# A routing table summed from bf16 parts in place of f32 products

**Trace summary.** One profiled execution on the slowest core, in us unless ns is written; L12 is line 12 of the kernel. 1 busy time (PEld: TensorE's weight loads), 2 busy tenths in 40 slices (PEclk: granted clock), 3 DMA queues, 4 the chain that ended last, 5 costly groups with the idle time before them and its releaser, 6 DMA issues. The chain is left out here.

```text
span 4082.3 us, 63091 instructions
## 1 busy us (share of the span) xinstructions
PE 3781.3 (93%) x21833; PEld 2448.0 (60%) x21834; DVE 1957.8 (48%) x4191; ACT 1559.3 (38%) x3427; POOL 546.0 (13%) x748
## 2 busy tenths in 40 slices
PE   6999999799899978999999799996999999599998
PEld 4667766555584534777777577773666555344444
DVE  1344333565585553111111278876333344678786
ACT  1122212355554431111111266664333222277775
POOL 0000000100170011111111001101000000322222
PEclk8999999899999998999999899997999999699999
DMA  6222121222515477556556212215221033488974
GB/s 239 77 84 74 70 91 63 87 71 85 164 77 197 157 270 292 190 179 213 185 184 204 65 50 68 66 38 152 63 87 56 26 134 123 181 305 288 323 243 103
DMA packets 227152, 573.83 MB, mean 141 GB/s; under 512 B 28154, under 2 KB 100986, under 8 KB 211118
## 3 DMA queue, kind: packets, MB, share of 16 engines
q1 hardware_dynamic: 177742, 395.92, 27.7%
q0 software_dynamic: 49248, 175.79, 14.7%
HBM read 433.59 MB, written 137.93 MB: 140 GB/s over the span
## 5 line engine op out<-in xcount | busy, mean ns | idle before, releaser
L880 PE MATMUL inp_psU<-inp_w,inp_hT 128*128 128x512 f32 (+3 forms) x1376 | 420.8, 464 | 0.0
L880 PEld LDWEIGHTS inp_psU<-inp_w,inp_hT 128*128 128x128 f32 x1376 | 256.0, 190 | 152.7 <-issue 122.4
L4244 DVE COPY moe_bu<-moe_wu 128x1024 f32 x480 | 299.1, 697 | 39.1 <-issue 16.2
L4131 PE MATMUL moe_psU<-moe_bu,shared_weights 128*32 128x256 f32 x3840 | 293.9, 382 | 0.0
L4131 PE MATMUL moe_psU<-moe_wu,shared_weights 128*32 x1280 | 292.8, 382 | 1.1 <-DVE moe_bu L4244 1.1
L876 PE MATMUL inp_psU<-inp_hT,inp_w 128*128 128x256 f32 x1088 | 244.2, 385 | 9.2 <-DVE inp_tm L682 4.5
L2807 ACT ACTIVATE moe_sg<-moe_psG 128x256 f32<-128x256 f32 x64 | 24.6, 384 | 567.8 <-PE moe_psG L2766 567.8
L2824 DVE TENSOR_TENSOR moe_hT<-moe_sg,moe_psG 128x256 f32<-128x256 f32 x64 | 26.9, 421 | 438.5 <-ACT moe_sg L2807 438.5
L3491 PE MATMUL inp_psU<-shared_weights,inp_w 128*128 128x256 f32 x1024 | 232.5, 383 | 1.8 <-ACT shared_weights L3231 1.8
L876 PEld LDWEIGHTS inp_psU<-inp_hT,inp_w 128*128 128x128 f32 x1088 | 207.9, 193 | 41.3 <-issue 3.9
L2766 PE MATMUL moe_psG<-moe_xT,moe_u_w 128*128 128x256 f32 x1024 | 231.5, 379 | 0.0
(11 more groups left out here) (696 smaller groups left out, 7161.8 us busy)
## 6 DMA issues: line engine op xcount, KB each, us to landing
moe_wu<-in_w_up SPq DMA_DIRECT2D x32, 2048.0 KB, 9.3
moe_d_w<-in_w_down SPq DMA_DIRECT2D x16, 2048.0 KB, 10.4
moe_wd<-in_w_down SPq DMA_DIRECT2D x32, 1024.0 KB, 11.5
moe_u_w<-in_w_up SPq DMA_DIRECT2D x15, 2048.0 KB, 13.4
mod_w<-in_w_ada SPq DMA_DIRECT2D x24, 1024.0 KB, 12.5
inp_mod_w<-in_w_mod SPq DMA_DIRECT2D x16, 1024.0 KB, 4.9
xn<-out_xn POOLq DMA_DIRECT2D x32, 512.0 KB, 3.8
shared_weights<-in_w_gate SPq DMA_DIRECT2D x8, 2048.0 KB, 8.6
```

Of the source, the lines that this page charges most:

```text
L880: mm = pe.matmul(psU[:, u % NB, 0:n], hT[:, par, k, j * P:(j + 1) * P], w[:, k, lo:lo + n], start=(k == 0), stop=(k == KD - 1))
L4131: mm = pe.matmul(psU[c, f, 0:2 * P], xT[:, p, k, c], w, start=(k == 0), stop=(k == KD - 1), tile_position=(0, g * LOT))
L4244: ins = dve.tensor_copy(bu[:, g - 1, f, c, :].rearrange("p k n -> p (k n)").unsqueeze(1), wu[:, bass.ds(slots[g - 1], 1), f, c, :].rearran ...
```

**Old kernel.**

- time, median of 3 runs: 4081.91 us (4081.62 to 4088.99)
- the profiled execution, its own time: 4084.6 us
- its span, mean granted TensorE clock: 4082.3 us, 0.965
- busy in the span: PE, DVE, ACT, POOL: 3781.3, 1957.8, 1559.3, 546.0 us
- 3540.5 to 3555 us (14.5 us): PE, DVE, POOL busy: 13.94, 7.15, 10.23 us, granted clock 0.50
- 3555 to 3570 us (15 us): PE, DVE, POOL busy: 6.32, 7.90, 3.84 us, granted clock 0.51
- 3600 to 4082 us (482 us): PE, DVE, POOL busy: 463.72, 376.40, 132.47 us, granted clock 0.99

**Task.**

```python
NK = N * TOP_K                       # 4096 assignments
order = jnp.argsort(flat_e)
counts = jnp.bincount(flat_e, length=N_EXPERTS_2)
...
dest = pad_starts[sorted_e] + (jnp.arange(NK) - starts[sorted_e])
row_tok = jnp.full((cap,), N, jnp.int32).at[dest].set(flat_tok[order])
row_w = jnp.zeros((cap,), jnp.float32).at[dest].set(flat_w[order])
...
def expert_block(args):
    rows, e = args
    xb = t_pad[rows]
    hid = jax.nn.silu(xb @ w_gate[e]) * (xb @ w_up[e])
    return hid @ w_down[e]
y_rows = y_rows.reshape(cap, D).astype(jnp.float32) * row_w[:, None]
y = jnp.zeros((N + 1, D), jnp.float32).at[row_tok].add(y_rows)[:N]
```

**Modification.** The operands of the products become bf16. The row number is split into two bf16 parts and the weight into three (five small operations on 32 or 64 values per partition), so that the parts add up to the f32 value; `put` holds five parts of 40 units in place of two, written by one broadcast multiply in each of the four steps in place of two, and each product has 200 columns in place of 80. Behind the products VectorE copies the 200 sums out of PSUM and adds the parts up again before it writes `row_table` and `row_from`.

```diff
--- before.py
+++ after.py
@@ -3810,6 +3810,7 @@
     T, E = SEQ // P, EXPERTS2
     T0 = EARLY_ROWS
     TH = T // 2
+    PARTS = 5
     with Stage(nc, "route") as s:
         choice = RowChoice(nc, s, "late", T0, T, picks.last_logits, picks)
         oh = s.sb("oh", [P, 2, T, E])
@@ -3836,14 +3837,16 @@
         block_expert = s.sb("block_expert", [P, UNITS2, LOTS])
         unit_sum = s.sb("unit_sum", [P, UNITS2])
         spare = s.sb("spare", [P, 1])
-        at_lane = s.sb("at_lane", [P, 2, T, P])
-        at_unit = s.sb("at_unit", [P, 2, T, UNITS2])
-        put = s.sb("put", [P, 2, T, 2, UNITS2])
+        at_lane = s.sb("at_lane", [P, 2, T, P], BF16)
+        at_unit = s.sb("at_unit", [P, 2, T, UNITS2], BF16)
+        part = s.sb("part", [P, PARTS, 2, T], BF16)
+        put = s.sb("put", [P, 2, T, PARTS, UNITS2], BF16)
+        total = s.sb("total", [P, PARTS, UNITS2])
         psC = s.ps("psC", [P, 2, BANK])
         psK = s.ps("psK", [P, BANK])
         psE = s.ps("psE", [P, BANK])
         psB = s.ps("psB", [P, BANK])
-        psR = s.ps("psR", [P, 2 * UNITS2])
+        psR = s.ps("psR", [P, PARTS * UNITS2])
         names = ("built", "early_marked", "early_summed", "last_marked", "marked", "counted", "dch", "ended", "ends_turned", "below_made", "below_summed",
                  "placed", "spread", "spread_back", "tabled", "passed")
         (built, early_marked, early_summed, last_marked, marked, counted, dch, ended, ends_turned, below_made, below_summed,
@@ -3964,6 +3967,11 @@
             dve.wait_ge(placed, 1)
             ch.done(dve.tensor_tensor(value[:, 0, :, :], token[:, :].unsqueeze(1).to_broadcast([P, 2, T]), spot[:, 0, :, :], ALU.subtract))
             ch.done(dve.tensor_copy(value[:, 1, :, :], picks.of[:, 2:4, :]))
+            ch.done(dve.tensor_copy(part[:, 0:2, :, :], value[:, :, :, :]))
+            ch.done(dve.tensor_tensor(value[:, :, :, :], value[:, :, :, :], part[:, 0:2, :, :], ALU.subtract))
+            ch.done(dve.tensor_copy(part[:, 2:4, :, :], value[:, :, :, :]))
+            ch.done(dve.tensor_tensor(value[:, 1, :, :], value[:, 1, :, :], part[:, 3, :, :], ALU.subtract))
+            ch.done(dve.tensor_copy(part[:, 4, :, :], value[:, 1, :, :]))
             dve.wait_ge(ends_turned, 1)
             ch.done(dve.tensor_copy(ends[:, :], psE[0:E, 0:1]))
             dve.tensor_scalar(below[:, :], lots[0:E, :], ends[:, 0:1], None, ALU.is_ge).then_inc(below_made, 1)
@@ -3971,9 +3979,8 @@
                 for rows in halves:
                     ch.done(dve.tensor_tensor(at_unit[:, k, rows, :], unit[:, :].unsqueeze(1).to_broadcast([P, TH, UNITS2]),
                                               spot[:, 1, k, rows].unsqueeze(2).to_broadcast([P, TH, UNITS2]), ALU.is_equal))
-                    for a in range(2):
-                        ins = dve.tensor_tensor(put[:, k, rows, a, :], at_unit[:, k, rows, :],
-                                                value[:, a, k, rows].unsqueeze(2).to_broadcast([P, TH, UNITS2]), ALU.mult)
+                    ins = dve.tensor_tensor(put[:, k, rows, :, :], at_unit[:, k, rows, :].unsqueeze(2).to_broadcast([P, TH, PARTS, UNITS2]),
+                                            part[:, :, k, rows].rearrange("p a t -> p t a").unsqueeze(3).to_broadcast([P, TH, PARTS, UNITS2]), ALU.mult)
                     if k == 0:
                         ch.done(ins)
                         ins = lanes(dve, k, rows)
@@ -3986,8 +3993,10 @@
             ch.done(dve.tensor_scalar(done_by[:, :], cnt[:, 2, :], float(P - 1), None, ALU.add))
             ch.done(dve.tensor_scalar(done_by[:, :], done_by[:, :], 7, None, ALU.logical_shift_right))
             dve.wait_ge(tabled, 1)
-            ch.done(dve.tensor_scalar(row_table[:, :, 0], psR[:, 0:UNITS2], spare[:, :], None, ALU.add))
-            dve.tensor_copy(row_table[:, :, 1].bitcast(F32), psR[:, UNITS2:2 * UNITS2])
+            ch.done(dve.tensor_copy(total[:, :, :].rearrange("p a u -> p (a u)"), psR[:, :]))
+            ch.done(dve.tensor_tensor(total[:, 0:2, :], total[:, 0:2, :], total[:, 2:4, :], ALU.add))
+            dve.tensor_tensor(row_table[:, :, 1].bitcast(F32), total[:, 1, :], total[:, 4, :], ALU.add)
+            ch.done(dve.tensor_scalar(row_table[:, :, 0], total[:, 0, :], spare[:, :], None, ALU.add))
             dve.tensor_scalar(row_from[:, :], row_table[:, :, 0], float(SEQ - 1), None, ALU.min)
 
 
```

**After the run.** New time over old: 1.0015, so close to no change.

The kernel after took 4090.44 us (median of 22 runs), the kernel before 4084.02 us beside it (22 runs): a ratio of 1.0015, 95% interval 1.0009 to 1.0021. One of the 22 runs of the kernel after was slow (6030.03 us at a granted clock of 0.614), and the ratio leaves it out; the median of the other 21 is 4089.72 us. By the ratio that is 6 us slower (3.7 to 8.6), where 1 us faster was forecast. The profiled execution took 4089.72 us, its span is 4087.8 us.

What follows compares the result with a forecast made beforehand. TensorE was taken to end the routing's sums last; ending 1.6 us earlier, less 0.6 us for VectorE's added copy and additions, gave 1.0 us gained, passed on one to one. Forecast 4080.9 us, range 4077 to 4085.

Steps and rivals of the forecast that it cites:

- TensorE sets the end of the sums before, and bf16 takes its work away: End of routing: TensorE's f32 products end last, at 3554.80 us; in bf16 they end near 3553.2, 1.6 us earlier.
- VectorE's added work: Routing: 3.6 us more over four broadcast multiplies plus 1.1 us for five conversions, last operand at about 3550.9 us.
- GpSimd's last one-hot stays where it was, level with VectorE: Routing: GpSimd's last one-hot stays at 3550.73 us, level with VectorE's last operand at about 3550.9 us.
- its way to the other side: Routing: VectorE's longer work stretches GpSimd's sixteen compares from 0.84 to 1.15 us, last at 3555.7, kernel about 4086 us.
- The tail: Routing, behind the products: VectorE's copy of 200 elements and two more additions cost about 0.6 us.
- The routing's time is passed on one to one: From routing to expert stage: the 1.0 us gained reaches the kernel's time in full, since the gather waits for this table.

**Why the prediction was wrong.**

The forecast was 4080.9 us, 1 us faster, with a range of 4077 to 4085 us; the kernel took 4090.44 us, 6 us slower than the kernel before it (ratio 1.0015, 1.0009 to 1.0021). Two things made it slower: GpSimd was held off by VectorE's longer operations, which made the routing 2.3 us longer, and TensorE's code came to lie elsewhere, which brought pauses behind code fetches into the first expert units, worth 1.5 us by the traces; the timings give about 3 us for it, hardly clear of their noise. The step that turned the forecast is the first: GpSimd's work was taken to end when it had ended before.

- **TensorE sets the end of the sums before, and bf16 takes its work away: right.** It was busy from 3540.86 to 3554.80 us in f32. In bf16 eight products behind the last operand took 1.64 us (GpSimd's end at 3551.38 to 3553.02 us); 1.6 to 2.8 us had been said.
- **VectorE's added work: near in size.** The fourth of its multiplies that write `put` was to end 13.8 us after the places are known (the end of the copy into `spot`), 4.7 us later than before; it ended after 14.33 us (3533.68 to 3548.01), 5.3 us later. The 3.6 us put down for the four multiplies does not follow from the costs named for them (1.82 less two times 0.49, four times, is 3.3); 3.7 us was measured, as each two short multiplies had overlapped to 0.9 us, and the five conversions took 1.4 us in place of 1.1. 1,600 bf16 elements took 1.82 to 1.88 us, as the f32 rate of 1.04 ns an element gave. The Trainium skill ("VectorE: DVE Perf Modes", section Mode 2×_1P — pack two bf16 into one 32-bit read) asks for 16-bit data and a step of one; one input of this multiply repeats each value over 40 elements, and the trace shows no faster rate.
- **GpSimd's last one-hot stays where it was, level with VectorE: wrong, and this step turned the sign.** GpSimd compares a row of lane numbers with each place, sixteen times, for the one-hots of the second choice. It had ended 13.59 us after the places are known and was taken as fixed. Its sixteen compares took 17.53 us in place of 13.42, and the last ended after 17.70 us, as late as the whole f32 sum had before (17.66 us). Behind it still come the products (1.64 us) and the longer tail: 0.04 + 1.64 + 0.66 = 2.34 us, which is the routing's growth from 18.35 to 20.69 us. A compare takes 0.60 us with VectorE on short single-input work and up to 2.28 us beside its 1.8 us multiplies of two inputs. Cut to one column they still took a median of 1.05 us, so it is the other engine's instruction that they wait for. With the second choice's one-hots moved to VectorE, 2.5 us more of work on it, the routing fell to 19.45 us. Had GpSimd ended as before, VectorE's last multiply would have come last, and the routing would have taken an estimated 14.33 + 1.64 + 1.35 = 17.3 us, the 1.0 us of gain that was forecast. The Trainium skill says that GpSimd shares its SBUF interfaces with VectorE and contends with VectorE instructions that have two SBUF inputs ("GPSIMD Engine Reference", section 8, Key points); the trace agrees, with 0.60 against 2.28 us. The prediction had this as its way to the other side, at a mean of 1.15 us a compare, with about 4086 us for the kernel; 1.10 us was measured. It had the mechanism and almost the size, and the range left it out.
- **The tail, the added copy and sums behind the products, 0.6 us: right.** From the end of the products to that of `row_from` went 0.69 us before and 1.35 us after.
- **The routing's time is passed on one to one, with no term for the code behind it: wrong.** An f32 product is two weight loads and two matmuls in the trace, a bf16 product one of each, so the change takes 64 instructions out ahead of the expert stage. With the routing unchanged, 48 tiny products put into the kernel before where TensorE idles (192 instructions, which give the later code the same place within a 16 KB block as the change does) brought 2.5 us of pauses into the first expert units, where it had 0.4 us. With 16 of them put into the kernel after, which gives its 64 instructions back, its 2.9 us of pauses fell to 0.4 us and its ratio from 1.0015 to 1.0007. With 64, a whole block, the kernel after kept 2.5 us of pauses and a ratio of 1.0015. From the first output multiply of the expert stage to the ninth (nine units) the traces have 103.1 to 104.7 us in the four kernels with the code moved, mean 103.8, and 101.7 to 102.9 us in the four with the code in its old place, mean 102.3: 1.5 us. By the timings, the three pairs that differ in the code's place and have the tiny products in one of the two differ by 0.0008 (kernel after), 0.0011 (kernel after with the second choice's one-hots on VectorE) and 0.0002 (kernel before), mean 0.0007 or 2.9 us; each ratio is known to 0.0009 only, and the kernel before with a whole block of the tiny products has the same 1.0002 as the one with the code moved, so the size is loose. The Trainium skill calls the crossing of a 16 KiB block of code "mostly hidden" ("Runtime: NRT & Kernel Launch", section Instruction fetch mechanics). In the kernel before it is hidden: its one pause of 0.4 us stands at a place where 0.2 to 0.3 us recur in later passes of the expert loop, without a fetch. In the kernel after five of ten crossings cost 0.24 to 1.05 us each.
- **The range.** It was set around 4081.91 us, the median of three runs of the kernel before; 22 runs gave 4084.02 us, 2.1 us higher and 1 us under the range's upper end. So the 9.5 us between forecast and result are 2.1 us of base, the 1.0 us of gain that did not come and 6.4 us of loss. The range was built from the routing's own terms; from the base of 22 runs the routing's 2.3 us alone would have passed its upper end (4086.4 us).

With both causes undone at once, as far as it went (the second choice's one-hots on VectorE, TensorE's instruction count put back), the ratio was 1.0002 (0.9993 to 1.0011); the trace of that kernel still has 1.1 us of longer routing.

What stays open: 2.3 us and 1.5 to 2.9 us make 3.8 to 5.2 us of 6.1. Counted from the known places to the end of the kernel, the traces of the kernel after (as it is, and with a whole block of tiny products) are 6.6 us longer on average than those of the kernel before (the same two): 2.3 us in the routing, 0.5 us from there to the first output multiply, 2.4 us in nine units and 1.4 us behind them. For that last part no cause was shown. The wait for the weights of a late expert, near 3995 us, was 2.1 to 3.2 us in the five profiles with the bf16 sums and 1.1 to 1.8 us in the three with the f32 sums; what links the two was not tried. Why a fetch is late at one place of the code and in time at another is not shown either. Once the loop of four units has been run through, the fetches stop (none of the instruction queue from 3667 to 4024 us in the kernel before, one at 3716.8 us in the kernel after), and so do the pauses within runs of products.

**What to carry to other kernels.**

When one engine is taken off the critical path, price the engine that comes next with the work that the change puts beside it, not with its old duration: a helper on GpSimd slows down when VectorE's two-input operations get longer, even if its own work is the same. A saved or added instruction on TensorE moves all its later code; for effects of 0.1%, put instructions in where it idles, to restore the place, before a difference is charged to the change itself. In a stage that hangs on several engines, the lead of the last but one over the last to finish is all that can be won by making the last one faster: here VectorE had ended 8.6 us and GpSimd 4.1 us ahead of TensorE, and both moved.

**What was not expected of the hardware.**

A GpSimd compare of a single column took a median of 1.05 us beside VectorE, longer than one of 128 columns on its own (0.60 us). Pauses of 0.20 to 1.25 us in TensorE's runs of products follow 16,384-byte fetches of code by 1.0 to 2.3 us, and 64 instructions more or less, far ahead of them, decided for the runs of the up and down products whether they occur (2.9 us against 0.4 us in all).
